# Cross-attention with the weight products QK and VO formed once per core, a DVE residual and a ring of five tiles

## The chip, the cores and the metric

The kernel runs on all 8 NeuronCores of one Trainium2 chip. Each core runs the same program on its own data, without talking to the others. The metric is the device time in microseconds of the slowest core. A core has five engines with queues of their own that meet only at semaphores: TensorE (PE, matmul), VectorE (DVE), ScalarE (ACT), GpSimd (POOL) and SyncE (SP). Here POOL does little more than issue the DMAs that cast or accumulate (its queue is called software DMA), and SP issues the plain ones (hardware DMA). Matmuls write to PSUM; ACT and DVE read it and write to SBUF.

## The reference

One decoder layer over x (2 x 8192 x 1024): a token mixer, a cross-attention into 256 memory tokens, and a SwiGLU feed-forward, each with RMSNorm before and after and a residual.

```python
h = h + rms_norm(token_mixer(rms_norm(h, n_pre_mix), ...), n_post_mix)
y = mem_cross_attention(rms_norm(h, n_pre_x), rms_norm(mem, n_mem), w_q, w_kv, w_o)
h = h + rms_norm(y, n_post_x)
h = h + rms_norm(swiglu(rms_norm(h, n_pre_ffn), w_gate, w_up, w_down), n_post_ffn)

def mem_cross_attention(h, m, w_q, w_kv, w_o):     # 4 heads of 256, 256 memory tokens
    q = (h @ w_q).reshape(B, S, 4, 256)
    k, v = jnp.split(m @ w_kv, 2, axis=-1)         # each reshaped to (B, 256, 4, 256)
    scores = jnp.einsum('bshd,bmhd->bhsm', q, k) * 256 ** -0.5
    p = jax.nn.softmax(scores, axis=-1)
    o = jnp.einsum('bhsm,bmhd->bshd', p, v).reshape(B, S, 1024)
    return o @ w_o
```

## The kernel before

Each core owns 2048 tokens of one sequence. Activations stand transposed: 128 partitions by 8 chunks (`KC`) of features, tokens along the free dimension. The program is written out by hand as five streams, `pe_prog`, `act_prog`, `dve_prog`, `pool_prog`, `sync_prog`; what stands in a stream is run in that order, and every dependence is a semaphore wait.

**Mixer** (to about 631 us). A loop over t = -1 to 14 works on blocks of 512 tokens (`NT`); the first twelve only rebuild the recurrent state, the last four (`own(t)`) give output. On the side the loop forms keys and values of the memory (`k_keys`, `k_values`, evacuated by `k_evac`) and fills TensorE's gaps with throw-away matmuls (`busy`). Its PSUM results go through two buffers of 1024 columns (`unit`, order in the list `lun`, a buffer is free when `lfree` says so). The output projection makes units Y(n, 0) and Y(n, 1) for each of 8 tiles n of 256 tokens; Y(4, 0) and later ones run behind the loop, the tail. For each Y unit ACT makes a copy and a square (`o_evac`), and DVE scales the tile (`o_post`); `h1_add` then adds it in HBM onto a copy of x, in the tensor `h1d`, with an accumulating DMA of POOL.

**Attention**. 8 tiles of 256 tokens. Three PSUM buffers (`a_unit`, order in `units`) take turns; a unit waits until the one three places before it is evacuated. For tile i: SP loads it from `h1d` (L398); ACT squares it (`a_sqx`), PE sums the squares over features with a matrix of ones (`a_pre`), ACT forms the reciprocal root (`a_rstd`), DVE multiplies gain and root in (`a_apply`, eight scalar-tensor-tensor operations). PE makes queries (`a_q`, L812, 64 matmuls), ACT evacuates them (`a_qev`); PE makes scores (`a_scores`, L822), DVE row maxima (`a_max`, L1637), ACT exponentials (`a_exp`), DVE divides (`a_norm`, L1386 with a reciprocal L1646); PE transposes (`a_trans`, L832), ACT evacuates (`a_tev`), PE multiplies with values (`a_pv`, L844), DVE evacuates (`a_vev`, L1657), PE projects (`a_out`, L856), ACT evacuates and squares (`a_oev`), PE sums (`a_post`, L801), ACT `a_prstd`, DVE scales (`a_res`, L1382), and POOL adds the result in HBM (L540). PE's loop body i holds queries of tile i+1, transposes, values and output of tile i, scores of tile i+1. POOL issues two blocks of gate or up weights per tile between the accumulating DMAs (L533; 16 blocks, each 704 KB as bf16, cast from f32), and w_down's halves (L536, L538) at the last tile's P·V and at the end of attention, since they lie on the attention's weights.

**Feed-forward**. 8 tiles of 256 tokens: 11 steps of gate and up matmuls (`f_gu`, L944, L947), 176 matmuls of down projection (`f_down`, L962), the input of the next tile loaded by SP into one of two buffers (`h2t`). The first tile's input is squared and normalised inside the attention code (`a_sqx(8)`, `a_apply(8)`).

Of the kernel before, what the change touches and what calls it, by code (L numbers as in the profile page):

```python
# [64 lines left out]
def build_program():  # L65
# [9 lines left out]
    w_q_d = din("w_q", [128, KC * D])  # L75
# [17 lines left out]
    with ExitStack() as st:  # L93
# [22 lines left out]
        qT = [None, ar.alloc([KC, NM], BF16)]  # L116
# [10 lines left out]
        qT[0] = ar.alloc([KC, NM], BF16)  # L127
# [17 lines left out]
        nmx, ssum, rcp = small[:, 0:8], small[:, 8:16], small[:, 16:24]
# [82 lines left out]
        def flat(ap):  # L228
# [20 lines left out]
        g_sq, g_st, g_sl, g_sr, g_ge, g_bn, g_vl, g_vr, g_ln, g_ws = (  # L249
            sem("g_sq"), sem("g_st"), sem("g_sl"), sem("g_sr"), sem("g_ge"), sem("g_bn"), sem("g_vl"), sem("g_vr"),  # L250
# [20 lines left out]
        f_sq, f_ys, f_st, f_ln, f_rs, f_xn, f_g, f_u, f_si, f_ac, f_dn, f_ev, f_po = (  # L271
            sem("f_sq"), sem("f_ys"), sem("f_st"), sem("f_ln"), sem("f_rs"), sem("f_xn"), sem("f_g"), sem("f_u"), sem("f_si"),
# [26 lines left out]
        for t in range(-1, NS - 1):  # L299
# [7 lines left out]
            if kv(t) is not None:  # L307
                lun.append(("K", kv(t), 0))
            if i is not None:
                lun += [("Y", 2 * i + 1, 0), ("Y", 2 * i + 1, 1)]  # L310
        lun += [("Y", n, u) for n in range(4, NMT) for u in range(2)]
# [5 lines left out]
        def lfree(u):  # L317

            kind, n, h = u
            return {"R": (l_th, 4 * n + 2 * h + 1), "I": (l_th, 4 * n + 2 * h + 2),  # L320
                    "UV": (g_ge, 2 * n + 2), "K": (k_ev, n + 1),
                    "Y": (o_ev, 2 * n + h + 1)}[kind]


        units = [("Q", 0, 0), ("Q", 0, 1), ("S", 0, 0), ("S", 0, 1)]
        for i in range(NMT):
            if i + 1 < NMT:
                units.append(("Q", i + 1, 0))
            units.append(("T", i, 0))
            if i + 1 < NMT:  # L330
                units.append(("Q", i + 1, 1))
            units += [("V", i, 0), ("V", i, 1), ("O", i, 0)]
            if i + 1 < NMT:
                units += [("S", i + 1, 0), ("S", i + 1, 1)]
            units.append(("O", i, 1))
        upos = {u: n for n, u in enumerate(units)}
        evn, on, evc, oc_ = {}, {}, 0, 0
        for u in units:
            if u[0] == "V":
                oc_ += 1  # L340
                on[u] = oc_
            else:
                evc += 1
                evn[u] = evc
# [11 lines left out]
        def sync_prog(e):  # L356
# [34 lines left out]
            for i in range(NMT):  # L391
# [3 lines left out]
                if i >= 3:  # L395
                    e.wait_ge(a_xn, KC * (i - 2))
                e.wait_ge(h1s[i % 3], 16 * (i // 3 + 1))
                e.dma_start(out=flat(xa[i % 3]), in_=h1d[i]).then_inc(a_x[i % 3], 16)  # L398
            for i in range(2):
                e.wait_ge(a_xn, KC * (NMT - 1 + i))  # L400
                e.wait_ge(h2s[i], 16)
                e.dma_start(out=flat(h2t[i]), in_=h1d[i]).then_inc(f_x[i], 16)
            for t in range(NFT):
# [4 lines left out]
                if t + 2 < NFT:  # L408
                    e.wait_ge(f_o[t % 2], 32 * (t // 2 + 1))
                    e.wait_ge(h2s[t % 2], 16 * (t // 2 + 2))  # L410
# [1420 lines left out]
```

## Time and profile before

| | us |
|---|---|
| median of 3 runs (1313.75 to 1316.02) | 1314.96 |
| the profiled execution's own time | 1314.45 |
| its span on the slowest core (cores: 1305.8 to 1312.9) | 1312.9 |
| PE busy / weight loads busy | 1146.7 / 817.6 |
| DVE busy | 797.8 |
| ACT busy | 739.1 |
| POOL busy | 89.9 |
| DMA, mean over the span | 87 GB/s |

The span runs from the first to the last instruction of a core. A matmul row's busy time holds the pipeline's latency, so one group's cost is read from its start to the start of the next group. Where a row has [x <-E], the engine was idle for x us before it and E released it. The table is an average over three stages with different limits; the stretches are told apart below.

### The profile page before, as it was taken

The numbers are of one execution on the slowest core, as the hardware profiler recorded it, in microseconds if no ns is written. First come the engines' busy times: TensorE is split into PE (matmuls) and PEld (weight loads), VectorE is DVE, ScalarE is ACT, GpSimd is POOL, SyncE is SP. The second block draws the span as 40 slices with busy tenths as digits, with TensorE's granted clock in tenths as the row PEclk, the third lists the DMA queues.
The fourth block names the chain that finished last, engine by engine and source line by source line (L and its number), as shares of the span: only waits on it lengthen the run. The fifth ranks groups of instructions, "written<-read, shape, count | busy, mean of one in ns | idle before, by whom it ended". The sixth has DMA issues, their size and how long they took to land.

```text
span 1312.9 us, 22245 instructions; the slowest of 8 cores (1305.8 to 1312.9 us)
## 1 busy us (share of the span) xinstructions
PE 1146.7 (87%) x8432; PEld 817.6 (62%) x8432; DVE 797.8 (61%) x1014; ACT 739.1 (56%) x1069; POOL 89.9 (7%) x129
## 2 busy tenths in 40 slices
PE   3577799999998887768799997979999999999995
PEld 1233344444444334446688876868888888888885
DVE  2789798988999878676555655224334343433432
ACT  3766688877878646876557675424233342423322
POOL 1001011111111210000000101000000000000000
PEclk9879898999999888899999998989999999999998
DMA  9555565325440622259749897961010101101000
GB/s 275 141 82 142 101 119 106 80 49 131 95 97 1 97 32 49 32 120 161 153 97 169 121 168 120 168 110 58 8 65 1 65 1 66 37 29 66 1 33 32
DMA packets 18504, 114.27 MB, mean 87 GB/s; under 512 B 2272, under 2 KB 2656, under 8 KB 11616
## 3 DMA queue, kind: packets, MB, share of 16 engines
q0 software_dynamic: 10944, 62.66, 30.8%
q1 hardware_dynamic: 7456, 50.19, 11.4%
q8 instruction: 69, 1.13, 0.4%
q14 instruction: 35, 0.29, 0.1%
HBM read 133.56 MB, written 33.55 MB: 127 GB/s over the span
## 4 chain that ended last, share of the span: by engine, by line
PE 54%; ACT 16%; DVE 13%; issue 10%; DMA 5%; POOL 1%; DVEq 0%; ACTq 0%; SPq 0%; POOLq 0%
ACT mem L988 14%; PE pmem L962 12%; PE pmem L947 10%; PE pmem L944 10%; PE pmem L586 7%; DVE mem L1390 4%; PE pmem L580 4%; DVE mem L1382 4%; DMA mem<-w_down 4%; PE pmem L697 3%; PE pmem L856 2%; ACT L988 2%; DVE mem L1467 2%; DVE mem L1386 1%; PE pmem L607 1%
## 5 line engine op out<-in xcount | busy, mean ns | idle before, releaser
L988 ACT ACTIVATE mem<-pmem 128x512 f32<-128x512 f32 (+7 forms) x258 | 186.2, 746 | 368.5 <-PE pmem L947 189.5
L1390 DVE SCALAR_TENSOR_TENSOR mem<-mem 128x512 f32<-128x512 f32 (+4 forms) x472 | 315.7, 737 | 56.6 <-ACT mem L988 49.6
L988 ACT ACTIVATE mem<-mem 128x512 f32<-128x512 f32 (+7 forms) x310 | 300.5, 1011 | 47.1 <-DVE mem L1390 22.6
L988 ACT ACTIVATE mem<-pmem,mem 128x256 f32<-128x256 f32 (+1 forms) x352 | 177.0, 580 | 93.4 <-PE pmem L607 42.1
L1382 DVE TENSOR_TENSOR mem<-mem,pmem 128x512 bf16<-128x512 f32 (+1 forms) x96 | 69.6, 731 | 200.4 <-ACT mem L988 199.2
L944 PE MATMUL pmem<-mem 128*128 128x256 bf16 x1408 | 182.5, 273 | 0.0
L947 PE MATMUL pmem<-mem 128*128 128x256 bf16 x1408 | 182.5, 273 | 0.0
L1382 DVE TENSOR_TENSOR mem<-mem 128x1024 f32<-128x1024 f32 (+3 forms) x85 | 140.4, 1667 | 65.1 <-ACT mem L988 63.5
L586 PE MATMUL pmem<-mem 128*128 128x512 bf16 x640 | 157.4, 403 | 16.2 <-DVE mem L1382 16.2
L962 PE MATMUL pmem<-mem 128*128 128x256 bf16 x1408 | 157.9, 274 | 7.4 <-DMA mem<-w_down 7.4
L962 PEld LDWEIGHTS pmem<-mem 128*128 128x128 bf16 x1408 | 138.6, 98 | 24.6 <-issue 7.7
L947 PEld LDWEIGHTS pmem<-mem 128*128 128x128 bf16 x1408 | 137.8, 98 | 15.9
L944 PEld LDWEIGHTS pmem<-mem 128*128 128x128 bf16 x1408 | 137.8, 98 | 15.9
L580 PE MATMUL pmem<-mem 128*128 128x512 bf16 x472 | 123.4, 419 | 18.5 <-ACT mem L988 18.5
L586 PEld LDWEIGHTS pmem<-mem 128*128 128x128 bf16 x640 | 65.0, 103 | 103.0 <-issue 39.1
L988 ACT ACT_TABLE_LOAD x69 | 88.5, 1283 | 56.7 <-PE pmem L607 30.5
L580 PEld LDWEIGHTS pmem<-mem 128*128 128x128 bf16 x472 | 49.2, 106 | 87.0 <-issue 43.4
L1467 DVE TENSOR_TENSOR_SCAN mem<-mem 128x512 f32<-128x512 f32 x64 | 77.0, 1265 | 2.8 <-DVE mem L1382 2.8
L1716 DVE TENSOR_REDUCE mem<-mem 128x256 bf16<-128x1024 bf16 x16 | 30.9, 1932 | 78.0 <-ACT mem L988 78.0
L1382 DVE TENSOR_TENSOR mem<-pmem,mem 128x1024 f32<-128x1024 f32 x40 | 48.9, 1224 | 45.1 <-PE pmem L586 41.7
L697 PE MATMUL pmem<-mem 128*128 128x256 bf16 x512 | 60.7, 280 | 13.5 <-ACT mem L988 7.9
L856 PE MATMUL pmem<-mem 128*128 128x256 bf16 x512 | 59.6, 272 | 13.6 <-ACT mem L988 8.4
(84 smaller groups left out, 852.5 us busy)
## 6 DMA issues: line engine op xcount, KB each, us to landing
h1d<-mem POOLq DMA_DIRECT2D x16, 1024.0 KB, 9.2
mem<-h1d SPq DMA_DIRECT2D x16, 1024.0 KB, 6.1
mem<-xs POOLq DMA_DIRECT2D x13, 1024.0 KB, 8.5
outp<-mem SPq DMA_DIRECT2D x16, 512.0 KB, 2.7
mem<-xs SPq DMA_DIRECT2D x6, 1024.0 KB, 22.0
mem<-w_uvg SPq DMA_DIRECT2D x3, 2048.0 KB, 12.1
mem<-w_gate POOLq DMA_DIRECT2D x8, 704.0 KB, 18.1
mem<-w_up POOLq DMA_DIRECT2D x8, 704.0 KB, 18.0
```

Of the source, the lines that this page charges most:

```text
L580: e.matmul(ps[6], lhsT=ones1024, rhs=obig, start=True, stop=True)
L586: ins = e.matmul(halves(p[:, j * NT:(j + 1) * NT]), lhsT=w_[:, k, c * 128:(c + 1) * 128], rhs=chunk(xb[t % 2], k), start=(k == 0), stop=(k ...
L697: ins = e.matmul(p[:, jj * NM:(jj + 1) * NM], lhsT=w_out[:, k, oc * 128:(oc + 1) * 128], rhs=r, start=(k == 0), stop=(k == KC - 1))
L856: ins = e.matmul(p[:, jj * NM:(jj + 1) * NM], lhsT=w_o[:, k, oc * 128:(oc + 1) * 128], rhs=oT[:, k, :], start=(k == 0), stop=(k == KC - 1))
L944: e.matmul(b[:, j * 512:j * 512 + NF], lhsT=wgH[hf][:, k, fo:fo + 128], rhs=fxn[t % 2][:, k, :], start=(k == 0), stop=(k == KC - 1))
L947: ins = e.matmul(b[:, j * 512 + NF:j * 512 + 2 * NF], lhsT=wuH[hf][:, k, fo:fo + 128], rhs=fxn[t % 2][:, k, :], start=(k == 0), stop=(k == ...
L962: ins = e.matmul(b[:, jj * NF:(jj + 1) * NF], lhsT=wd[:, k, oc * 128:(oc + 1) * 128], rhs=fact[:, k, :], start=(k == 0), stop=(k == FC - 1))
L988: return e.activation(out=out, in_=in_, func=func, **kw)
L1382: return e.tensor_tensor(out=out, in0=a, in1=b, op=op)
L1390: return e.scalar_tensor_tensor(out=out, in0=a, scalar=s, in1=b, op0=op0, op1=op1)
L1467: e.tensor_tensor_scan(out=tm[:, c, :], data0=thr[t % 2][:, c, :], data1=thi[t % 2][:, c, :], initial=state[:, c:c + 1], op0=ALU.mult, op1 ...
L1716: e.tensor_reduce(out=fsum[1 + hf], in_=fsq[:, 4 * hf:4 * hf + 4, :].rearrange("p k n -> p n k"), axis=mybir.AxisListType.X, op=ALU.add).t ...
```

## The change

Scores are x̂ W_q K^T. The new code forms the product M = W_q K^T / 16 once per core (4 heads of 1024 x 256, tile `smat`, with the norm's gain folded in) and N = V W_o once (1024 x 1024, written over w_o in place). Per tile then remain x M, softmax, and P N.

- The reciprocal root of the input norm is now per token on the partition: it scales the maxima and, as the scale operand, the exponentials. `a_tstat` sums squares with 16 matmuls of one column; `a_trstd` works on 2 columns. The tile is cast, not multiplied (`a_cast`).
- Queries, their evacuation, P·V and its evacuation go. Scores are 32 matmuls of 512 columns (L852). The transposed probabilities are evacuated by DVE.
- M units (8, each 8 matmuls, evacuated by DVE in four parts) and N units 4 to 7 (4 matmuls each, evacuated by ACT) stand in the tail; N units 0 to 3 in iteration t = 12, in place of 12 `busy` matmuls.
- DVE adds the residual in SBUF (`a_res`: a multiply and an add per half), SP stores the tile, and five buffers (`xq`) go round: tile i+5 is loaded when tile i's store has landed. One buffer of output (`yg0`) where there were two.
- POOL issues eight weight blocks at once and the other eight as `a_h2` counts 1 to 6 half residuals. w_down's first half waits for the last score.

```diff
-            for i in range(NMT):
+            for i in range(5):
...
-                if i >= 3:
-                    e.wait_ge(a_xn, KC * (i - 2))
+                if i == 3:
+                    e.wait_ge(l_u, len(lun))
                 e.wait_ge(h1s[i % 3], 16 * (i // 3 + 1))
-                e.dma_start(out=flat(xa[i % 3]), in_=h1d[i]).then_inc(a_x[i % 3], 16)
-            for i in range(2):
-                e.wait_ge(a_xn, KC * (NMT - 1 + i))
-                e.wait_ge(h2s[i], 16)
-                e.dma_start(out=flat(h2t[i]), in_=h1d[i]).then_inc(f_x[i], 16)
+                e.dma_start(out=flat(xq[i]), in_=h1d[i]).then_inc(a_x[i], 16)
+            for i in range(NMT):
+                e.wait_ge(a_h2, 2 * i + 2)
+                e.dma_start(out=h1d[i], in_=flat(xq[i % 5])).then_inc(h2s[i % 5], 16)
+                if i < 3:
+                    e.wait_ge(h2s[i], 16)
+                    e.wait_ge(h1s[(i + 5) % 3], 16 * ((i + 5) // 3 + 1))
+                    e.dma_start(out=flat(xq[i]), in_=h1d[i + 5]).then_inc(a_x[i], 16)
+                elif 4 <= i < 6:
+                    e.wait_ge(h2s[i % 5], 16 * (i // 5 + 1))
+                    e.dma_start(out=flat(h2t[i - 4]), in_=h1d[i - 4]).then_inc(f_x[i - 4], 16)
...
+            for n in range(4):
                 dst, src = (wgH, w_gate_d)[0:2] if n % 2 == 0 else (wuH, w_up_d)
...
+                for k in range(0, KC, 2):
+                    if n >= 2:
+                        e.wait_ge(a_h2, 2 * (n - 2) + k // 2 + 1)
+                    e.dma_start(out=flat(dst[n // 2][:, k:k + 2, :]),
+                                in_=src[n // 2][:, k * half:(k + 2) * half]).then_inc(f_w[n], 16)
+            e.wait_ge(a_mm, upos[("S", NMT - 1, 1)] + 1)
+            e.dma_start(out=flat(wd[:, 0:FH, :]), in_=w_down_d[0]).then_inc(f_w[4], 16)
+            e.wait_ge(a_mm, len(units))
...
+            def m_score(n):
...
+                for jj in range(4):
+                    for dd in range(2):
+                        ins = e.matmul(p[:, jj * 256:(jj + 1) * 256], lhsT=w_q[:, 2 * h + dd, (4 * q + jj) * 128:(4 * q + jj + 1) * 128],
+                                       rhs=kT[:, 2 * h + dd, :], start=(dd == 0), stop=(dd == 1))
...
+                if t == N_PRE:
+                    for n in range(4):
+                        n_value(n)
+                if i is None and kv(t) is None and t >= 0 and t != N_PRE:
                     busy(12)
...
             def a_scores(i, b):
...
+                e.wait_ge(a_xn, i + 1)
+                for g in range(2):
+                    for k in range(KC):
+                        ins = e.matmul(p[:, g * 512:(g + 1) * 512].rearrange("p (h m) -> p h m", h=2),
+                                       lhsT=xn[i % 2][:, k, b * 128:(b + 1) * 128],
+                                       rhs=smat.rearrange("p (h k) m -> p h k m", h=4)[:, 2 * g:2 * g + 2, k, :],
+                                       start=(k == 0), stop=(k == KC - 1))
...
+            def a_cast(i):
+                e.wait_ge(a_x[i % 5], 16 * (i // 5 + 1))
+                if i >= 2:
+                    e.wait_ge(a_mm, upos[("S", i - 2, 1)] + 1)
+                e.tensor_copy(out=flat(xn[i % 2]), in_=flat(xq[i % 5])).then_inc(a_xn, 1)
...
+                y, x = yg0[:, 4 * hf:4 * hf + 4, :], xq[i % 5][:, 4 * hf:4 * hf + 4, :]
+                TT(y, y, r, ALU.mult).then_inc(a_pm, 1)
+                e.wait_ge(a_pm, 2 * i + hf + 1)
+                TT(x, x, y, ALU.add).then_inc(a_h2, 1)
```

The loop bodies of iteration i, in the new file:

```python
# ACT
if i + 1 < NMT: a_exp(i + 1, 0)
if i: a_prstd(i - 1)
if i + 2 <= NMT: a_sqx(i + 2)
if i + 1 < NMT: a_exp(i + 1, 1)
a_oev(i, 0)
if i + 2 < NMT: a_trstd(i + 2)
if i == NMT - 2: a_frstd()
a_oev(i, 1)
# DVE
a_max(i + 1, 0); a_tev(i); a_norm(i + 1, 0); a_max(i + 1, 1); a_res(i - 1, 0)
a_cast(i + 2); a_norm(i + 1, 1); a_res(i - 1, 1)        # each where its tile exists
if i == NMT - 1: a_fapply()
```

Order on TensorE, one body of the attention loop before, from the queries of the next tile (L812) on; L832 transposes, L801 post statistics, L844 P·V, L792 input statistics, L856 output, L822 scores:

```order
L812 MATMUL pmem<-mem 128x256 x32
L832 MATMUL pmem<-mem 128x128 x16
L801 MATMUL pmem<-mem 128x256 x8
L812 MATMUL pmem<-mem 128x256 x32
L844 MATMUL pmem<-mem 128x256 x16
L792 MATMUL pmem<-mem 128x256 x8
L856 MATMUL pmem<-mem 128x256 x32
L822 MATMUL pmem<-mem 128x256 x16
L856 MATMUL pmem<-mem 128x256 x32
```

The same body now; L852 scores of the next tile, L863 transposes, L844 post statistics, L873 output, L827 input statistics of the tile after next:

```order
L852 MATMUL pmem<-mem 128x512 x16
L863 MATMUL pmem<-mem 128x128 x16
L844 MATMUL pmem<-mem 128x256 x8
L852 MATMUL pmem<-mem 128x512 x16
L873 MATMUL pmem<-mem 128x256 x32
L827 MATMUL pmem<-mem 128x1 x16
L873 MATMUL pmem<-mem 128x256 x32
```

The scores moved to the front of the body and into its middle, and two kinds of work are gone. On SP's queue, the attention stage before, with the semaphores that each load waits for:

```order
L398 DMA mem<-h1d 128x2048 [waits l_h,o_yr,h1s2]
L398 DMA mem<-h1d 128x2048 [waits a_xn,h1s0]
L398 DMA mem<-h1d 128x2048 [waits a_xn,h1s1]
L398 DMA mem<-h1d 128x2048 [waits a_xn,h1s2]
L398 DMA mem<-h1d 128x2048 [waits a_xn,h1s0]
L398 DMA mem<-h1d 128x2048 [waits a_xn,h1s1]
L402 DMA mem<-h1d 128x2048 [waits a_xn,h2s0]
```

And now, from the load of tile 4 on (L403 stores a tile, L407 loads tile i+5, L410 loads an input of the feed-forward):

```order
L400 DMA mem<-h1d 128x2048 [waits h1s1]
L403 DMA h1d<-mem 128x2048 [waits a_h2]
L407 DMA mem<-h1d 128x2048 [waits h2s0,h1s2]
L403 DMA h1d<-mem 128x2048 [waits a_h2]
L407 DMA mem<-h1d 128x2048 [waits h2s1,h1s0]
L403 DMA h1d<-mem 128x2048 [waits a_h2]
L407 DMA mem<-h1d 128x2048 [waits h2s2,h1s1]
L403 DMA h1d<-mem 128x2048 [waits a_h2] x2
L410 DMA mem<-h1d 128x2048 [waits h2s4]
```

Each load stands behind the store of the tile whose buffer it takes. On ACT, the end of iteration t = 12 before (the tanh of the gates, then the gelu, 128x2048):

```order
L988 ACTIVATE mem<-mem 128x1024 [waits l_cv,l_u]
L988 ACTIVATE mem<-pmem,mem 128x512 [waits l_sc,l_u]
L988 ACTIVATE mem<-pmem,mem 128x512
L988 ACTIVATE mem<-pmem,mem 128x512 [waits l_u]
L988 ACTIVATE mem<-pmem,mem 128x512
L988 ACTIVATE mem<-mem 128x2048 [waits l_gev]
```

And now:

```order
L1005 ACTIVATE mem<-mem 128x1024 [waits l_cv,l_u]
L1005 ACTIVATE mem<-pmem,mem 128x512 [waits l_sc,l_u]
L1005 ACTIVATE mem<-pmem,mem 128x512
L1005 ACTIVATE mem<-pmem,mem 128x512 [waits l_u]
L1005 ACTIVATE mem<-pmem,mem 128x512
L1005 ACTIVATE mem<-pmem 128x1024 [waits l_u] x4
L1005 ACTIVATE mem<-mem 128x2048 [waits l_gev]
```

The four copies of N units 0 to 3 stand between tanh and gelu.

## Rows read from the trace of the kernel before

**Rows 1.** Stretches: us, busy us (count) by engine, PE clock, DMA share, GB/s.
```profile
631.27:672.82 41.55, 33.09 (x283) 27.83 (x281) 22.33 (x50) 21.41 (x46) 2.83 (x4) 0.92 0.74 160
672.82:783.73 110.91, 102.25 (x963) 89.72 (x960) 64.40 (x120) 77.65 (x171) 9.85 (x15) 1.00 0.81 135
783.73:824.77 41.04, 34.07 (x298) 28.59 (x296) 18.91 (x33) 24.76 (x55) 4.46 (x7) 0.92 0.84 137
824.77:1312.90 488.13, 466.92 (x4257) 417.00 (x4254) 179.31 (x201) 161.47 (x244) 1.40 (x2) 0.98 0.19 48
```
**Rows 2.** Timeline of PE, one attention tile: start us, busy us, instructions.
```profile
717.10 3.66 PE L812 MATMUL pmem<-mem 128*128 128x256 bf16 x32
720.59 1.06 PE L832 MATMUL pmem<-mem 128*128 128x128 bf16 x16
721.52 1.03 PE L801 MATMUL pmem<-mem 128*128 128x256 bf16 x8
722.39 3.66 PE L812 MATMUL pmem<-mem 128*128 128x256 bf16 x32
...
739.27 3.66 PE L812 MATMUL pmem<-mem 128*128 128x256 bf16 x32
```
**Rows 3.** Timeline of PE in the mixer: one-column and 512-column matmuls.
```profile
209.48 0.54 PE L645 MATMUL pmem<-mem 128*128 128x1 bf16 x16
209.89 7.07 PE L655 MATMUL pmem<-mem 128*128 128x512 bf16 x32
216.79 1.89 PE L573 MATMUL pmem<-mem 128*128 128x512 bf16 x8
```
**Rows 4.** Groups by line and form, DVE, whole span: busy us, mean ns, idle before.
```profile
L1386 DVE TENSOR_SCALAR mem<-mem 128x256 bf16<-128x256 f32 x80 | 22.8, 351 | 1.9 <-DVE mem L1646 0.3
L1637 DVE TENSOR_REDUCE mem<-pmem 128x4 f32<-128x1024 f32 x16 | 18.8, 1220 | 5.1 <-PE pmem L822 5.1
...
L1386 DVE TENSOR_SCALAR mem<-mem 128x512 bf16<-128x512 f32 x40 | 16.8, 482 | 9.9 <-POOL mem L431 9.9
...
L1485 DVE CAST mem<-mem 128x512 bf16<-128x512 f32 x1 | 0.4, 428 | 0.1
```
**Rows 5.** Timeline of DVE in the feed-forward: two multiplies and two adds.
```profile
906.75 5.02 DVE L1382 TENSOR_TENSOR mem<-mem 128x1024 f32<-128x1024 f32 x4 [1.52 <-ACT mem L988]
```
**Rows 6.** ACT in the attention: output evacuation (timeline), square of a tile (by form).
```profile
732.98 1.57 ACT L988 ACTIVATE mem<-pmem,mem 128x256 f32<-128x256 f32 x4 [3.27 <-PE pmem L856]
734.43 1.04 ACT L988 ACTIVATE mem<-pmem 128x1024 bf16<-128x1024 f32 x1
...
L988 ACT ACTIVATE mem<-mem 128x2048 bf16<-128x2048 f32 x4 | 7.6, 1896 | 0.0
```
**Rows 7.** Timelines of ACT and DVE at the end of iteration 12.
```profile
487.57 3.73 ACT L988 ACTIVATE mem<-mem 128x2048 f32<-128x2048 f32 x2
...
495.79 8.92 DVE L1390 SCALAR_TENSOR_TENSOR mem<-mem 128x2048 f32<-128x2048 f32 x11 [0.93 <-ACT mem L988]
```
**Rows 8.** Timelines of ACT and DVE in the tail: Y unit, post scale.
```profile
607.58 1.92 ACT L988 ACTIVATE mem<-pmem 128x1024 f32<-128x1024 f32 x2
...
615.64 3.25 DVE L1390 SCALAR_TENSOR_TENSOR mem<-mem 128x256 f32<-128x256 f32 x8 [3.46 <-ACT mem L988]
```
**Rows 9.** DMA issues at 643, 657, 686 and 710: KB each, us to landing.
```profile
mem<-h1d SPq DMA_DIRECT2D x1, 1024.0 KB, 5.7
...
mem<-w_gate POOLq DMA_DIRECT2D x2, 704.0 KB, 10.1
...
mem<-h1d SPq DMA_DIRECT2D x1, 1024.0 KB, 14.1
...
mem<-h1d SPq DMA_DIRECT2D x1, 1024.0 KB, 15.3
```
**Rows 10.** Timeline of PE, down projection of the first feed-forward tile.
```profile
864.07 1.25 PE L962 MATMUL pmem<-mem 128*128 128x256 bf16 x10
872.73 10.61 PE L962 MATMUL pmem<-mem 128*128 128x256 bf16 x78 [7.40 <-DMA mem<-w_down]
```

More of the change, by code:

```diff
@@ L509, in pool_prog @@
             e.wait_ge(g_yb, 16)
[L510 removed]
+            e.dma_start(out=flat(w_q[:, 0:6, :]), in_=w_qt_d[:, 0:6 * D]).then_inc(c_wq, 16)
             e.wait_ge(h1c, 128)
@@ L789, in a_pre, with a_fstat @@
                     e.wait_ge(a_ln, i)
-                ins = None
+                for b in range(2):
+                    for k in range(KC):
+                        ins = e.matmul(ps[6][:, b:b + 1], lhsT=sqa[:, k, b * 128:(b + 1) * 128], rhs=ones1024[:, 0:1],
+                                       start=(k == 0), stop=(k == KC - 1))
+                ins.then_inc(a_st, 1)
+            def a_fstat():
+                e.wait_ge(a_sq, NMT + 1)
+                e.wait_ge(a_ln, NMT)
                 for k in range(KC):
@@ L834, in a_trans @@
                 ins.then_inc(a_mm, 1)
-            def a_pv(i, hf):
-                p = a_unit("V", i, hf)
-                e.wait_ge(a_ev, evn[("T", i, 0)])
-                ins = None
-                for jj in range(4):
-                    j = 4 * hf + jj
-                    h = j // 2
-                    for mc in range(2):
-                        ins = e.matmul(p[:, jj * NM:(jj + 1) * NM], lhsT=vv[:, mc, j * 128:(j + 1) * 128],
-                                       rhs=pT[:, 2 * h + mc, :], start=(mc == 0), stop=(mc == 1))
-                ins.then_inc(a_mm, 1)
             def a_out(i, hf):
                 p = a_unit("O", i, hf)
-                ins = None
+                e.wait_ge(a_te, i + 1)
                 for jj in range(4):
@@ L1215, in act_prog @@
                     k_evac(kv(t))
+                if t == N_PRE:
+                    for n in range(4):
+                        n_evac(n)
                 if i is not None:
@@ L1727, in f_post @@
                     TT(x, x, y, ALU.add).then_inc(f_po, 1)
+            for i in range(NMT):
+                if i + 1 < NMT:
+                    a_max(i + 1, 0)
+                a_tev(i)
+                if i + 1 < NMT:
+                    a_norm(i + 1, 0)
+                    a_max(i + 1, 1)
+                if i:
+                    a_res(i - 1, 0)
+                if i + 2 < NMT:
+                    a_cast(i + 2)
+                if i + 1 < NMT:
+                    a_norm(i + 1, 1)
+                if i:
+                    a_res(i - 1, 1)
+                if i == NMT - 1:
+                    a_fapply()
             for t in range(NFT):
```

376 lines of the change are left out of this document (180 added, 196 removed).

## The prediction

> **What bounds the kernel now.** I read the stretches first. From the start of the last memory-attention prologue at 631.27 us to the first feed-forward matmul at 824.77 the kernel spends 193.5 us: 41.6 of prologue and tile 0, five equal tiles in 110.9, and 41.0 from the start of iteration 6 to the feed-forward [rows 1]. In the five tiles TensorE is busy 102.3 of 110.9 us at the full granted clock (1.00, the 2.4 GHz level), VectorE 64.4, ScalarE 77.7: a tile takes 22.17 us and TensorE sets it [rows 1, 2]. The DMA share is 0.81 there and 0.84 after, so DMA is the second limit, near. The feed-forward behind it is TensorE almost without a gap, except in its first tile: its down projection stops 7.4 us for w_down and the next 78 matmuls take 10.4 us (busy 10.61 less a pipeline's 0.2) where 78 at the 0.109 us of [rows 2] take 8.5, as after a fall to the 1.2 GHz level [rows 10]. That is 9.3 us in one place. Ahead of 631 us the mixer is a chain that hops between ScalarE, VectorE and TensorE.
>
> **An attention tile, TensorE.** From starts in [rows 2]: half of the query projection (32 matmuls of 256 columns) 3.49 us, a statistics group of 8 0.87, so the 16 of P·V and the 16 of the old scores 1.75 each. 16 matmuls of 512 columns take half of 6.90, 3.45, and 16 matmuls of one column 0.41 [rows 3]. The 16 transposes take 0.93 [rows 2]. The new tile is scores 2 x 3.45, transposes 0.93, post statistics 0.87, output 2 x 3.49, input statistics 0.41: 16.1 us. Against 22.17 the query projection (6.98), P·V (1.75), the old scores (1.75), 0.46 of statistics and 1.7 of gaps go, and 6.90 of scores come.
>
> **Does another engine take over?** VectorE's in-order loop runs from one second-half score to the next: score 3.45, maximum 1.22 [rows 4] with its new 4-wide scaling and two semaphore hops 0.6, half residual 2.5 (half of the 5.02 of four such operations, [rows 5]), cast, normalisation 1.45, half residual 2.5, then ScalarE's output evacuation 2.5 (four at 1.57 and a square, [rows 6]), post statistics 0.87. The cast of 2048 is not in the trace. From 512 to 256 elements one-source operations differ by 0.131 us, and a 512 cast takes 0.428 [rows 4]: 0.428 + 6 x 0.131 = 1.2 us; at the one element a cycle of two-source work it would be 2.3. I take 1.2, the same operation being the nearest row. The loop is 16.4 us, or 17.5 with the dear cast. ScalarE, 15.5 busy a tile now, loses two evacuations of 0.96 [rows 8] and a 2048-wide one near the 1.90 of its 2048-wide square [rows 6]: 11.7 of 16 remain. The transposed evacuation moves to VectorE, 1.2 to 2.3 us, in a place where TensorE still has a score to do. I take **16.5 us a tile**, five tiles 82.5: **-28.4**. Iteration 6 to the feed-forward, walked the same way (no seventh score; the residual of tile 6 and the eight multiplies of the first feed-forward tile end last), is 33.7 without a stall: **-7.3**.
>
> **What is added ahead.** The value-output products 0 to 3 stand in iteration 12, where TensorE has a filler, but their four ScalarE copies stand between the tanh and the gelu at 487.57, and this ScalarE work is what VectorE waits for at 495.79 (0.93 us) [rows 7]. Four copies at 0.95, the wait for the first pair and one hand-over through the two PSUM buffers: 5.9, less slack: **+5.5** (from 0, if the chain has slack that I missed, to 7). In the tail eight M units of 0.87 and four N units of 0.86 are 10.4 us of TensorE; the ring of two buffers makes them wait for 1.92 us evacuations of Y units and for 3.25 us post-scales on VectorE [rows 8]. Walking the units in their order, the first score starts 17.9 us later than the first query matmul did, and the prologue after it takes 26.0 instead of 41.6, since projection, evacuation and P·V are out of its chain: **+2.3** (-3 to +7).
>
> **The first feed-forward tile.** w_down's first half is issued one tile earlier, and the second at the end of attention still has 39.3 us of gate and up matmuls before it is needed; 704 KB blocks in pairs land in 10.1 us on an idle queue [rows 9], so 2.8 MB takes about 18. The stop goes: **-9.3**.
>
> Without DMA trouble the sum is 5.5 + 2.3 - 28.4 - 7.3 - 9.3 = -37.2, a span of 1275.7.
>
> **What is late next: the tile ring.** Before, gate and up blocks were released two a tile. Now eight go at once, the other eight by the residual of tile 2, and each tile's store and the load of tile i+5 run through SP's queue one behind the other (the load waits for the store's landing). A 1 MB load takes 5.7 us alone but 14.1 to 15.3 while weight blocks run [rows 9]. 11.5 MB of blocks at 0.17 MB/us (two blocks, 1.44 MB, in 10.1 less some 1.7 of fixed time) is 68 us alone, and each MB on SP's queue costs them 6.6: busy from about 668 to 765, iterations 0 to 5 whole. Loads 14.5; a store beside casts isn't in the trace: between 5 (alone) and 14.5, I take 11.5, nearer to the load under load. Then tile 5 comes 26 us after store 0 (699 to 725; its square ends 1.1 us after TensorE wants the statistics), tile 6 at 751 (the queue itself is the bound: +9.5), tile 7 +1.5. Behind the statistics stand the second output half and the next scores. Last, the first feed-forward tile is loaded into tile 4's buffer: store 4 leaves 2 us into iteration 6, lands 5.5 later, the load runs beside w_down, 13 us, so it is there at +20.5, and ScalarE's square of it stands **ahead of** exp(7,1). From there square 1.9, exp, output evacuations, post statistics, reciprocal roots, residual 5.0 and the multiplies 3.3 are 20.8 us: 41.3 instead of 33.7, +7.6. In all **+19.7** (0 to 43).
>
> A rule weighed here: the Trainium skill ("DMA: Bandwidth & Descriptors", Queues, rings and completion order) has each DMA engine go round its queues packet by packet, which suggests an even split. The rows show 14.1 to 15.3 for 5.7 alone, a third and not a half; by the rule's half share the time is the first rival's, by the rows' third it is mine.
>
> Sum: -37.2 + 19.7 = **-17.5**, span 1295.4. The profiled run stood 1.55 us over its span and the median 0.5 over that run: 1297.5, **1297**.
>
> **Rivals.** (1) *Half share.* Store and load take about 9.6 each beside the weights (5.7 less 1.8 of fixed time, doubled, and the fixed time again): tile 5 at 718, tile 6 at 737, tile 7 at 757, all in time; only the last load costs, +19 in iteration 6, so 39.8 instead of 33.7. -37.2 + 6.1 = -31.1: 1283. For it: packets alternate, and the 10.1 us pair shows DMA engines that aren't full. Against: four loads near 14.5. (2) *Slower than before: the ring starves.* With 20 us for each transfer (SP alone has 2 MB a tile, and eight blocks stand at once where two did) tile 5 stalls 15 us, tile 6 23, the last load some 4 more than a free queue: feed-forward at 839, +14.7 - 9.3: 1320. It decides from store plus load of about 37 us; the rows give 20 to 29. (3) *VectorE is the bound:* dear cast and dear transposed evacuation, 17.5 to 17.7 us a tile, +5 to 6, partly under the ring's stalls: 1301. (4) *The silu of the first unit* waits for store 6, which shares the queues with w_down: TensorE's third buffer runs out 10.5 us in; +0 to 4, within the range. (5) *Little comes of it:* the ahead part at its dear end (14) and the ring at 33: within 0.2% of before.
>
> **How the numbers follow.** Mine with (3) and (4), 1289 to 1305: 0.48. Half share or a free ring, 1274 to 1289: 0.30. Between 1305 and 1312: 0.08. Within 0.2% (about what a measurement of this kernel can tell from no change): 0.03. Slower, by (2): 0.09. Below 1274: 0.02. So faster 0.88, same 0.03, slower 0.09. The range leaves out the lowest and the highest tenth: 1277 to 1312.
>
> **What would show it.** Right: tile period near 16.5 in iterations 1 and 2, longer in 3 and above all 4, with TensorE waiting at the one-column statistics for ScalarE's square and that for a load from h1d; SP loads of 13 to 15 us; the first feed-forward matmul some 8 us earlier than before; no wait for w_down; the gelu of iteration 12 some 5 us later. Wrong: equal tiles through iteration 5 (half share), a VectorE that is never idle (3), or a feed-forward start later than 834 us (2).

## The result and the profile after

The changed kernel takes **1311.79 us** (median of 12 runs, 1309.77 to 1314.19) against 1316.12 for the kernel before on the same chips (12 runs): a ratio of **0.997, 95% interval 0.9962 to 0.9979**. It is faster, but by 4.3 us where 17.5 were forecast. 1311.79 lies inside the range of 1277 to 1312, at its very end, in the band 1305 to 1312 that the forecast gave 0.08. Executions in which the cores of one die showed a lower granted clock are left out of every ratio below (three of the six of experiment 3, one each of 6 and 9).

The page of the profiled execution:

```profile
span 1310.8 us, 21514 instructions; the slowest of 8 cores (1293.2 to 1310.8 us)
...
PE 1124.5 (86%) x8062; PEld 779.0 (59%) x8100; DVE 807.3 (62%) x1014; ACT 718.9 (55%) x1053; POOL 83.4 (6%) x121
...
L964 PE MATMUL pmem<-mem 128*128 128x256 bf16 x1408 | 184.1, 274 | 19.3 <-DVE mem L1400 18.4
```

Of the 19.3 us that TensorE idles ahead of the gate matmuls (line 964), 18.4 are one wait. The stretches of core 0, cut at the first score (656.26), the score that opens iteration 1 (683.88), the one that opens iteration 6 (777.51) and the first feed-forward matmul (811.12), in the columns of [rows 1]:

```profile
656.26:683.88 27.62, 24.10 (x167) 14.17 (x164) 16.46 (x38) 15.50 (x46) 5.16 (x9) 0.94 0.88 179
683.88:777.51 93.63, 85.31 (x682) 59.47 (x680) 59.81 (x99) 60.93 (x154) 4.80 (x8) 0.95 0.92 184
777.51:811.12 33.61, 27.60 (x218) 20.55 (x216) 22.86 (x34) 19.52 (x49) 0.86 (x2) 0.95 0.77 180
811.12:1310.80 499.68, 467.56 (x4255) 417.21 (x4255) 181.73 (x203) 160.29 (x243) 0.20 (x1) 0.97 0.14 43
```

Against [rows 1]: the five tiles take 93.6 us instead of 110.9, iteration 6 to the feed-forward 33.6 instead of 41.0, and the feed-forward 499.7 instead of 488.1. Of what the attention saved, 11.6 us are lost in a stretch whose matmuls nobody changed. They go here (timeline of TensorE, core 0; L964 and L967 are the gate and up matmuls, and the last row of the fence is the down projection of the first feed-forward tile):

```profile
811.12 1.03 PE L964 MATMUL pmem<-mem 128*128 128x256 bf16 x8 [0.93 <-DVE mem L1408]
...
821.60 1.04 PE L967 MATMUL pmem<-mem 128*128 128x256 bf16 x8
841.04 1.86 PE L964 MATMUL pmem<-mem 128*128 128x256 bf16 x8 [18.41 <-DVE mem L1400]
842.70 1.91 PE L967 MATMUL pmem<-mem 128*128 128x256 bf16 x8
...
871.45 1.80 PE L982 MATMUL pmem<-mem 128*128 128x256 bf16 x15
```

Three gate/up units (twelve such groups of eight, 10.5 us) and one group of statistics between them (0.9 us) are made, then all PSUM pairs are full. TensorE stops 11.4 us into the feed-forward, for 18.4 us, and starts again at its 1.2 GHz level (groups of eight 1.7 us apart instead of 0.87). The down projection, which stopped for w_down before [rows 10], now starts without a wait. Who is late is read on the chain of waits (start us, us, what) and on ScalarE's timeline:

```profile
797.75 14.50 DMA h1d<-mem
812.31 0.32 SPq L410
812.72 25.37 DMA h1d<-mem
838.22 0.08 ACT L1005
```

```profile
838.22 1.28 ACT L1005 ACT_TABLE_LOAD   x1 [25.39 <-DMA h1d<-mem]
839.51 1.09 ACT L1005 ACTIVATE mem<-pmem 128x512 f32<-128x512 f32 x2
```

The first silu, ScalarE's evacuation of a gate unit (line 1371 waits for `h2s[1] >= 32`), writes its result into the buffer that tile 6 had, so it waits until **store 6 has landed**. That store waits on SP's queue: line 409 has SP wait for the landing of store 5 before it issues the load of feed-forward tile 1, and store 6 stands behind both. VectorE had finished tile 6's residual at 807.6; the store is issued at 812.7 and takes 25.4 us; the second half of w_down was issued at 810.8, and experiment 3 shows that this is why. All eight cores show this stop, 10.2 to 18.4 us long.

One core of each kernel misleads by some us ahead of the attention, since cores differ there: the core shown in the rows of before was the last of its eight. So this table takes the time of each event on all eight cores of both profiled executions, and takes the median of the eight; the first row is a time, each later one the distance to the event above:

| event (us) | before | after | change | forecast |
|---|---|---|---|---|
| tail's first 512-column statistics | 601.0 | 607.0 | +6.0 | +5.5 |
| from there to the first query matmul / score | 27.5 | 49.0 | +21.4 | +17.9 |
| from there to the opening of iteration 1 | 41.5 | 26.9 | -14.6 | -15.6 |
| iterations 1 to 5 | 110.7 | 92.2 | -18.5 | -16.3 |
| iteration 6 to the feed-forward | 42.2 | 33.6 | -8.6 | +0.3 |
| feed-forward | 487.0 | 497.7 | +10.7 | -9.3 |

### The profile page after: what moved, and what is told of

The parts are those of the page before. It is cut to its first block, busy times and chain, and to the rows that moved or that the text cites. A ratio compares the mean times of both kernels' runs of the same rounds, so it can differ in the third digit from the quotient of the medians.

```text
span 1310.8 us, 21514 instructions; the slowest of 8 cores (1293.2 to 1310.8 us)
## 1 busy us (share of the span) xinstructions
PE 1124.5 (86%) x8062; PEld 779.0 (59%) x8100; DVE 807.3 (62%) x1014; ACT 718.9 (55%) x1053; POOL 83.4 (6%) x121
## 4 chain that ended last, share of the span: by engine, by line
PE 57%; ACT 14%; DVE 11%; issue 10%; DMA 7%; POOL 1%; DVEq 0%; ACTq 0%; SPq 0%; POOLq 0%
PE pmem L982 12%; ACT mem L1005 12%; PE pmem L964 11%; PE pmem L967 11%; PE pmem L592 6%; DVE mem L1408 5%; DMA h1d<-mem 4%; PE pmem L586 4%; PE pmem L732 4%; DVE mem L1400 3%; ACT L1005 2%; DVE mem L1404 2%; PE pmem L852 1%; PE pmem L613 1%; PE pmem L873 1%
## 5 line engine op out<-in xcount | busy, mean ns | idle before, releaser
L1005 ACT ACTIVATE mem<-pmem 128x512 f32<-128x512 f32 (+5 forms) x242 | 162.0, 687 | 363.1 <-PE pmem L967 188.9
L1005 ACT ACTIVATE mem<-mem 128x512 f32<-128x512 f32 (+8 forms) x310 | 298.6, 1003 | 60.1 <-DVE mem L1408 22.6
L1408 DVE SCALAR_TENSOR_TENSOR mem<-mem 128x512 f32<-128x512 f32 (+4 forms) x408 | 289.8, 779 | 56.4 <-ACT mem L1005 55.8
L1005 ACT ACTIVATE mem<-pmem,mem 128x256 f32<-128x256 f32 (+1 forms) x352 | 181.9, 588 | 83.7 <-PE pmem L613 40.8
L964 PE MATMUL pmem<-mem 128*128 128x256 bf16 x1408 | 184.1, 274 | 19.3 <-DVE mem L1400 18.4
L1400 DVE TENSOR_TENSOR mem<-mem 128x1024 f32<-128x1024 f32 (+3 forms) x101 | 160.5, 1598 | 41.4 <-ACT mem L1005 38.1
L967 PE MATMUL pmem<-mem 128*128 128x256 bf16 x1408 | 183.3, 273 | 0.0
L592 PE MATMUL pmem<-mem 128*128 128x512 bf16 x640 | 152.1, 393 | 12.7 <-DVE mem L1400 12.7
L964 PEld LDWEIGHTS pmem<-mem 128*128 128x128 bf16 x1408 | 138.3, 98 | 36.5 <-issue 19.8
L982 PE MATMUL pmem<-mem 128*128 128x256 bf16 x1408 | 155.8, 273 | 0.0
L967 PEld LDWEIGHTS pmem<-mem 128*128 128x128 bf16 x1408 | 138.2, 98 | 16.5
L982 PEld LDWEIGHTS pmem<-mem 128*128 128x128 bf16 x1408 | 137.7, 98 | 16.0
L586 PE MATMUL pmem<-mem 128*128 128x512 bf16 x447 | 117.3, 419 | 21.6 <-ACT mem L1005 21.1
L592 PEld LDWEIGHTS pmem<-mem 128*128 128x128 bf16 x640 | 63.9, 101 | 94.9 <-issue 28.6
L586 PEld LDWEIGHTS pmem<-mem 128*128 128x128 bf16 x460 | 48.1, 106 | 85.7 <-issue 43.6
L732 PE MATMUL pmem<-mem 128*128 128x256 bf16 x512 | 64.8, 291 | 15.6 <-ACT mem L1005 9.2
L732 PEld LDWEIGHTS pmem<-mem 128*128 128x128 bf16 x512 | 52.8, 104 | 28.1 <-issue 19.1
## 6 DMA issues: line engine op xcount, KB each, us to landing
h1d<-mem SPq DMA_DIRECT2D x8, 1024.0 KB, 13.8
```

Of the source, the lines that this page charges most:

```text
L586: e.matmul(ps[6], lhsT=ones1024, rhs=obig, start=True, stop=True)
L592: ins = e.matmul(halves(p[:, j * NT:(j + 1) * NT]), lhsT=w_[:, k, c * 128:(c + 1) * 128], rhs=chunk(xb[t % 2], k), start=(k == 0), stop=(k ...
L732: ins = e.matmul(p[:, jj * NM:(jj + 1) * NM], lhsT=w_out[:, k, oc * 128:(oc + 1) * 128], rhs=r, start=(k == 0), stop=(k == KC - 1))
L964: e.matmul(b[:, j * 512:j * 512 + NF], lhsT=wgH[hf][:, k, fo:fo + 128], rhs=fxn[t % 2][:, k, :], start=(k == 0), stop=(k == KC - 1))
L967: ins = e.matmul(b[:, j * 512 + NF:j * 512 + 2 * NF], lhsT=wuH[hf][:, k, fo:fo + 128], rhs=fxn[t % 2][:, k, :], start=(k == 0), stop=(k == ...
L982: ins = e.matmul(b[:, jj * NF:(jj + 1) * NF], lhsT=wd[:, k, oc * 128:(oc + 1) * 128], rhs=fact[:, k, :], start=(k == 0), stop=(k == FC - 1))
```

## The experiments

Ratios are to the kernel before, timed beside each; the changed kernel itself stands at 0.9970. One hundredth is 13.2 us. The first four runs edit the changed kernel alone. Rows of the traces are of core 0; code is cut to the lines that matter.

**1. The silu's buffers elsewhere.**

```
-fsg = [ar.at(A_BASE + KC * NM * 4 + 2048 * r, [2, NF], F32) for r in range(2)]
+fsg = [ar.at(aw_end - 2048, [2, NF], F32), ar.at(aw_end + KC * NM * 6, [2, NF], F32)]
...
-e.wait_ge(h2s[1], 32)
+e.wait_ge(h2s[3], 16)
```

VectorE's partial sums for the next tile stay in tile 6's buffer; the wait for store 6 moves to them (`f_presum(1)`, not shown), far behind this stop.

> The two buffers of the first silu leave tile 6's residual buffer: one lies in the 2048 bytes that tile 3 left behind (the silu now waits for store 3, long landed), one in memory of its own. Theory (buffer): TensorE's stop of 18.4 us on core 0 after the third gate/up unit, and the three groups at half clock behind it (2.5 us), are only the silu's wait for the landing of store 6; both go, 19 to 21 us less than the changed kernel, about 1291 us. Rival (queues full): the wait shown is the last of several, and w_down or the load of feed-forward tile 1 stops TensorE right behind; then 0 to 6 us less.

Measured: **0.9825** (0.9803 to 0.9847), 1292.05 us; 19 us less than the changed kernel. Behind the first feed-forward matmul TensorE has no wait over 0.8 us on any of the eight cores up to 880 us, w_down's included. The buffer theory holds: one dependency that is only an overlap of memory was worth 19 us. Store 6 still takes 23.0 us here, and it no longer matters.

**2. Store 6 ahead of the load.**

```
-elif 4 <= i < 6:
-    e.wait_ge(h2s[i % 5], 16 * (i // 5 + 1))
-    e.dma_start(out=flat(h2t[i - 4]), in_=h1d[i - 4]).then_inc(f_x[i - 4], 16)
+elif i in (4, 6):
+    r = (i - 4) // 2
+    e.wait_ge(h2s[4 if r == 0 else 0], 16 * (r + 1))
+    e.dma_start(out=flat(h2t[r]), in_=h1d[r]).then_inc(f_x[r], 16)
```

> On SP's queue store 6 is put ahead of the load of feed-forward tile 1, whose wait for the landing of store 5 held it back until 812.7 us although tile 6's residual was done at 807.6. Theory (order and queue): store 6 leaves 5 us earlier and has no load ahead of it; it takes 14.5 us as store 5 did, lands near 822 to 828, and the stop shrinks from 18.4 us to 3 to 9: 9 to 15 us less. Rival (w_down alone): the store takes 25 us beside w_down wherever it stands; then 5 us less.

Measured: **0.9813** (0.9797 to 0.9828), 1290.56 us, 21 us less than the changed kernel: more than expected. SP's timeline shows both stores in one row, store 5 at 792.42 and store 6 11 us later, 803.3; the DMA issues of 802 to 804 us and POOL's timeline show why it is quick:

```profile
792.42 11.18 SPq L403 DMA_DIRECT2D h1d<-mem  x2
```

```profile
h1d<-mem SPq DMA_DIRECT2D x1, 1024.0 KB, 6.0
```

```profile
781.58 0.53 POOL L544 DMA_DIRECT2D mem<-w_down  x1 [45.16 <-PE pmem L853]
806.51 0.53 POOL L547 DMA_DIRECT2D mem<-w_down  x1 [24.41 <-PE pmem L874]
```

The store leaves before the second half of w_down is issued at 806.5, with the first about done, and lands in 6.0 us instead of 25.4. On the eight cores it takes 4.3 to 7.1 us. The expectation had the right order and a wrong duration: five microseconds on the queue were also the way out of the collision.

**3. w_down's second half behind store 6.**

```
 e.wait_ge(h2s[3], 16)
+e.wait_ge(h2s[1], 32)
 e.dma_start(out=flat(wd[:, FH:FC, :]), in_=w_down_d[1]).then_inc(f_w[5], 16)
```

> The second half of w_down is issued only when store 6 has landed; nothing else is changed. Theory (share of the DMA engines): without that casting transfer the load of feed-forward tile 1 and store 6, behind one another on SP's queue, take 5 to 6 us each instead of 23 and 25; store 6 lands near 820 to 824, the stop is 0 to 3 us, and w_down's second half lands near 845, ahead of the down projection at about 855: 15 to 21 us less. Rival (SP's queue by itself is slow there): the store still takes over 20 us, 0 to 4 us less, or slower if w_down then comes late.

Measured: **0.9822** (0.9801 to 0.9844). SP's order is as in the changed kernel and store 6 still leaves at 807.7, behind the load; but these two now land in 6.7 us (the load) and 10.1 us (the store):

```profile
mem<-h1d SPq DMA_DIRECT2D x1, 1024.0 KB, 6.7
```

```profile
h1d<-mem SPq DMA_DIRECT2D x1, 1024.0 KB, 10.1
```

```profile
820.79 1.03 PE L965 MATMUL pmem<-mem 128*128 128x256 bf16 x8 [3.21 <-DVE mem L1401]
```

A stop of 3.2 us is left on core 0, none over 0.8 us on the other seven, and the down projection starts unhindered at 848.7. So the 25.4 us are the casting transfer beside the store and not SP's queue by itself. The changed kernel's own trace agrees: on four of its cores the load ahead of store 6 was done in 6.1 to 8.9 us, and the store, from then on beside the cast alone, still took 20.8 to 25.4. Experiments 1 to 3 take the same stop away at its three links (the buffer, the order, the traffic) and agree within their intervals.

**4. Weight blocks two a tile, as before.**

```
-if n >= 2:
-    e.wait_ge(a_h2, 2 * (n - 2) + k // 2 + 1)
+b = 2 * n + k // 4
+if k % 4 == 0 and b:
+    e.wait_ge(a_h2, 2 * b)
```

> The gate and up blocks are released as in the kernel before: two at the start and two behind each tile's residual, instead of eight at once and one behind each half residual. Theory (ring of tiles): the stops at the one-column statistics (2.2 us in iteration 4, 5.0 in iteration 5) and the half clock behind them come from loads and stores of 14 to 18 us beside the eight blocks; they shrink to under 2 us, iterations 1 to 5 take 82 to 86 us instead of 93.6, and the last blocks and both halves of w_down crowd the end, so the stop for store 6 grows by 0 to 8 us: 0 to 10 us less in all. Rival (each transfer beside any block is as slow): the ring's stops stay within 1.5 us of what they are.

Measured: **0.9947** (0.9931 to 0.9963), 3 us less; the interval just touches that of the changed kernel, and the stretches below carry the reading. The ring's stops vanish altogether: in the changed kernel TensorE waited twice on core 0 at the one-column statistics (first fence), here five tiles take 82.9 us at the full clock, 16.6 a tile (second fence):

```profile
731.93 0.54 PE L827 MATMUL pmem<-mem 128*128 128x1 bf16 x16 [2.22 <-ACT mem L1005]
...
754.87 0.57 PE L827 MATMUL pmem<-mem 128*128 128x1 bf16 x16 [5.03 <-ACT mem L1005]
```

```profile
682.53:765.43 82.90, 80.94 (x682) 57.35 (x680) 60.07 (x99) 62.17 (x158) 4.22 (x8) 1.00 0.77 158
765.43:808.33 42.90, 29.12 (x219) 21.22 (x217) 22.40 (x34) 19.19 (x47) 4.01 (x8) 0.84 0.68 148
```

```profile
788.78 1.87 PE L837 MATMUL pmem<-mem 128*128 128x256 bf16 x8 [10.53 <-ACT mem L1006]
...
825.51 1.86 PE L965 MATMUL pmem<-mem 128*128 128x256 bf16 x8 [5.67 <-DVE mem L1401]
...
865.09 11.26 PE L983 MATMUL pmem<-mem 128*128 128x256 bf16 x78 [8.47 <-DMA mem<-w_down]
```

What the tiles gain, the end pays. The load of feed-forward tile 0 takes 13.8 us beside blocks, and its square, which stands ahead of exp(7,1), is late for TensorE's statistics of it: 10.5 us. The stop for store 6 is 5.7 us, smaller and not larger as expected. And the last blocks stand ahead of w_down, whose halves, issued 1.5 us apart, take 38.5 and 56.8 us, so the stop of [rows 10] is back at 8.5 us with half-clock matmuls behind it. The first and the last of these are mechanisms of the forecast that the changed kernel itself escapes; the expectation had the crowding at the end, but put its price on store 6.

The next runs all have the store order of experiment 2, so that no stop of 10 to 18 us blurs them; they are to be compared with its 0.9813.

**5. The value-output products 0 to 3 in the tail.** PE and ScalarE, the same move on both:

```
-if t == N_PRE:
-    for n in range(4):
-        n_value(n)
...
 o_pstat(5)
+n_value(0)
+n_value(1)
 m_score(2)
...
 a_tstat(0)
+n_value(2)
+n_value(3)
```

> On top of the store order of the run before (store 6 ahead of the load): the value-output products 0 to 3 leave iteration 12, where the filler stands again, and are made in the tail, two behind Y(6,0) and two behind Y(6,1). Theory (slack in iteration 12): there they put the gelu 3.9 us later but the Y units of that iteration only 1.2, so taking them out gives back 1 to 2 us, while the tail grows by 3.45 us of matmuls and two or four hand-overs, 5 to 8 us: 3 to 7 us slower than without the move. Rival (the prediction's price): iteration 12 gives back 5.5 us and the tail takes 4 to 6 more: within 1.5 us of no change.

Measured: **0.9870** (0.9855 to 0.9885), 7.5 us slower. The expectation's theory was made from one core of each kernel and fell: over all cores the tail starts at 600.9 us (median) instead of 606.6, as before the change. Iteration 12 thus gives back 5.8 us, the prediction's price. But the tail takes 9.4 us more (from there to the first score 58.1 instead of 48.7) for 3.45 us of matmuls, and the prologue 2.0 more. So the rival was right on iteration 12, and both were too low on the tail. Four products with their copies cost 6 us in iteration 12 and 9.4 in the tail. By the medians that is 5.6 us at the opening of iteration 1; the slowest core, which the time goes by, ends 7.9 us later (1295.8 against 1287.9), since the cores spread more.

**6. The statistics of tile 5 ahead of Y(6,0).**

```
-o_out(6, 0)
 o_pstat(5)
+o_out(6, 0)
```

> On top of the store order: in the tail TensorE makes the post statistics of tile 5 ahead of Y(6,0) instead of behind it; one line moves. Theory (ScalarE's order): ScalarE idles 8.4 us for these statistics until 623.4, and its reciprocal root, the square of attention tile 0 and the evacuation of Y(6,0) stand in a row behind them, for which TensorE then waits 3.94 us; made 5 us earlier they let the evacuation follow Y(6,0) at once, and the first score comes 3 to 5 us earlier: 3 to 5 us less. Rival (two buffers and the evacuations of the products on VectorE set the pace): the wait turns up at the next units, 0 to 1 us less.

Measured: **0.9788** (0.9772 to 0.9804), 3.3 us less. In the changed kernel (first two fences) ScalarE idles 8.4 us for these statistics and TensorE then waits 3.9 us for the evacuation behind them and falls to the 1.2 GHz level; with the edit (third fence) the wait is 1.3 us and the clock stays up:

```profile
623.39 0.38 ACT L1005 ACTIVATE mem<-pmem 128x256 f32<-128x256 f32 x1 [8.40 <-PE pmem L553]
```

```profile
628.04 1.86 PE L652 MATMUL pmem<-mem 128*128 128x256 bf16 x8 [3.94 <-ACT mem L1005]
629.70 4.33 PE L732 MATMUL pmem<-mem 128*128 128x256 bf16 x32
```

```profile
622.55 1.03 PE L653 MATMUL pmem<-mem 128*128 128x256 bf16 x8 [1.31 <-ACT mem L1006]
623.42 3.66 PE L733 MATMUL pmem<-mem 128*128 128x256 bf16 x32
```

By the medians of the cores the first score comes 5.7 us earlier than in experiment 2 (649.6 against 655.3), and it is 4.8 to 5.6 earlier at the openings of iterations 1 and 6 and at the feed-forward. The timed gain is smaller, and its interval overlaps that of experiment 2. Part of the difference is that the time goes by the slowest core, which ends 4.1 us earlier in the two profiled executions (1283.8 against 1287.9) where the median of the cores ends 5.5 earlier; the rest isn't settled.

**7. Four blocks at the start, three a tile.**

```
-if n >= 2:
-    e.wait_ge(a_h2, 2 * (n - 2) + k // 2 + 1)
+b = 4 * n + k // 2
+if b >= 4:
+    e.wait_ge(a_h2, (2 * (b - 4)) // 3 + 1)
```

> On top of the store order: four blocks of gate and up weights at the start instead of eight, then three a tile instead of two. Theory (ring): store 0 and the load of tile 5 meet fewer blocks, the stops at the one-column statistics in iterations 3 to 5 (2.4, 1.6 and 1.3 us in the run with the store order alone) shrink by 2 to 5 us, and the blocks still end ahead of w_down, so no stop of 10.5 us before the last tile as with two a tile: 2 to 5 us less. Rival (three blocks and 2 MB of tiles a tile are more than the DMA engines move): the stops move one or two tiles later and the blocks run into w_down: 0 to 5 us more.

Measured: **0.9853** (0.9836 to 0.9869), 5.3 us slower. The medians of the cores don't show it: iterations 1 to 5 take 90.1 us (90.6 in experiment 2), and the feed-forward starts at 805.7 (807.1). The slowest core shows part of it: it ends at 1291.0 us against 1287.9, although the profiled run was the fastest of its four. The cores fall into two groups. On four of them the load of tile 5 takes 6.2 to 7.4 us, and these end at 1277.8 to 1281.8; on the other four it takes 12.9 to 13.9, and they end at 1288.8 to 1291.0 (all eight of experiment 2: 1283.3 to 1287.9). The stops move as the rival said, from iterations 3 and 4 into 4 and 5 (on core 0 3.2 us at 749 and 1.3 at 769). Whether the load alone parts the groups isn't tested; what the run does show is that a time that goes by the slowest core gains nothing from this pacing.

**8. All sixteen blocks at once.** With the edit of experiment 6 too, so it is to be compared with 0.9788.

```
-if n >= 2:
-    e.wait_ge(a_h2, 2 * (n - 2) + k // 2 + 1)
```

> On top of the store order and the earlier statistics of tile 5 in the tail: all sixteen blocks of gate and up weights are issued at once, none waits for a residual. Theory (share of the DMA engines): 11.5 MB of casts stand ahead for some 68 us, store 0 and the load of tile 5, then store 1 and the load of tile 6, take their 12 to 20 us as before but the stops in iterations 3 to 5 come earlier and grow by 0 to 5 us together, while the blocks end some 20 us sooner, so that stores 3 to 6 and the load of the first feed-forward tile run in 5 to 6 us: within 3 us of the run without this edit. Rival (the ring starves when blocks are unpaced): tile 5 and tile 6 come 8 us late each, 10 us or more slower.

Measured: **0.9791** (0.9778 to 0.9805), no difference. Store 0, the load of tile 5, store 1 and the load of tile 6 take 12.0, 14.1, 16.1 and 13.5 us at the median of the cores, and 12.2, 13.7, 15.7 and 13.9 in experiment 6, where eight blocks go at the start. The rival falls: a ring transfer pays for running beside casts, not for how many are queued.

**9. The three edits that helped** (1, 2 and 6 together; no edit of its own).

> The three edits that helped in one kernel: the silu's buffers out of tile 6's, store 6 ahead of the load of feed-forward tile 1, and the post statistics of tile 5 ahead of Y(6,0). Theory: the first two remove the same stop, so together they give no more than one of them: as the run with store order and statistics, 1287 us, within 1.5 us. Rival (a few us of the wait for store 6 are left on some cores with the store order alone): 2 to 4 us less.

Measured: **0.9785** (0.9772 to 0.9798), 1285.21 us: the same as experiment 6, so 1 and 2 remove one and the same stop. This is the best version: 2.15% under the kernel before, 24 us under the changed one by the ratios.

## Why the prediction promised too much

Point by point, in its own order; "forecast" and "measured" as in the table above.

**Ahead of the attention: mechanism right, 4 us short.** Iteration 12 was priced at +5.5 and measured +6.0, and experiment 5 gets 5.8 back. The tail was priced at 17.9 and measured 21.4. The walk through the units had the evacuations and post scales, but not that ScalarE waits 8.4 us for the statistics of tile 5, which TensorE makes only behind Y(6,0) (experiment 6). The prologue's 26.0 was 26.9.

**The attention tile: right.** 16.5 us a tile were forecast (the old tile's gaps, given as 1.7 us, are 2.0 by the rows, which changes nothing in the sum); the ring without its stops gives 16.6 (experiment 4). The cast of 2048 elements, taken at 1.2 against a bound of 2.3, and the transposed evacuation measured

```profile
774.95 1.22 DVE L1658 CAST mem<-mem 128x2048 bf16<-128x2048 f32 x1
...
783.19 1.22 DVE L1687 COPY mem<-pmem 128x2048 bf16<-128x2048 bf16 x1
```

so the third rival (VectorE sets the tile) falls.

**The ring's stops: right in kind and size.** Tiles 5 to 7 were priced at 12.1 us, and stops and their clock cost 92.2 - 82.9 = 9.3 at the median. Loads of 14.0 and 15.2 us stand where 14.5 was taken; the stores, taken at 11.5, took 13.0, 18.3 and 21.5. The even split that the first rival worked out would have given 9.6 for each and equal tiles through iteration 5; no ring transfer of tiles 5 and 6 was that quick. The DMA queues of core 0 show the shares (queue 0 carries the casts, queue 1 SP's transfers; packets, MB, share of the engines' time): store 0 beside the blocks between 704 and 711 us (first fence), store 5 beside w_down's first half between 804 and 808 (second fence):

```profile
q0 software_dynamic: 181, 0.88, 78.1%
q1 hardware_dynamic: 91, 0.75, 26.0%
```

```profile
q0 software_dynamic: 31, 0.70, 84.2%
q1 hardware_dynamic: 31, 0.25, 15.6%
```

The round packet by packet that the prediction took from the Trainium skill ("DMA: Bandwidth & Descriptors", Queues, rings and completion order) agrees with the second fence: 31 packets each. But one of w_down's carries 22 KB and one of SP's 8 KB, so SP's transfer gets 16% of the time and 26% of the bytes: equal turns were not equal shares. Beside the blocks SP got one packet to two, and 26% of the time. In neither place was it a half.

The rate of the blocks was also misread: 10.1 us for two blocks [rows 9] is the median of 8.6 and 11.5, and the second landed 12.0 us after the first was issued. By that row w_down's half takes some 22 us (an estimate) and not 18; it took 19 to 27.

**The last load: wrong place, 7.6 us too dear.** It was to run beside w_down and take 13 us. It was issued at 784.5, w_down's first half only at 787.8, and the gate and up blocks had landed; it took 4.9 us (the DMA issues of 784 to 786 us):

```profile
mem<-h1d SPq DMA_DIRECT2D x1, 1024.0 KB, 4.9
```

Experiment 4, where blocks do run beside it, shows the stop that the prediction described, at 10.5 us.

**w_down: right.** -9.3 was forecast, its wait is gone, and with the silu's stop out of the way (experiment 2) the feed-forward takes 478.7 us, 8.3 less than before.

**The silu of the first unit: the step that failed.** The prediction named it, as its fourth rival: "TensorE's third buffer runs out 10.5 us in; +0 to 4, within the range". The 10.5 us of three units are exact (the statistics between them make it 11.4). The "+0 to 4" is not, and in the sum itself the wait stood at nothing: removing it gives 19 to 21 us (experiments 1 to 3). The prediction shows no working for it; a store that leaves when its residual is ready and takes the 11.5 to 14.5 us of the ring would fit it. Both fail. SP first waited for the landing of store 5 and issued the load of feed-forward tile 1, 5.1 us; and beside a w_down half of 2.8 MB the store took 25.4 us. From a residual at 807.6 to the landing that would have caused no stop, 819.7, there were 12.1 us; it took 30.5, and the difference is the stop of 18.4.

The terms together, from the table: up to iteration 1 the forecast was 5.0 us too low, in the tiles 2.2 too high, in the last tile 8.9 too high, and in the feed-forward 20.0 too low, 19.0 of which are the silu's stop (497.7 against 478.7 in experiment 2): 13.9 us net, where the timed medians differ from the forecast by 13.2 (-4.3 against -17.5). That the time still lies in the range is luck: the last load's error of 8.9 us made up for near half of the failed step. Nor was it the fifth rival ("little comes of it"), which had the ring at 33 us. Without the failed step the same working would have been 5 to 7 us too cautious.

## What to carry to other kernels

A buffer that is reused across a phase boundary is an edge from the last store of the old phase to the first write of the new one: list these edges, and for each walk the queue that carries the store, waits of other transfers included, up to its landing. When a large transfer is about to be issued, anything small that somebody waits for should leave before it: 5 us earlier on the queue were worth 21. And where stops are few us, compare medians over all cores, and the slowest core too, since the time goes by it: one core of each kernel put the cost of iteration 12 at 1.2 us instead of 6, and the medians alone missed 3 us of experiment 7.

## What the runs showed of the hardware

A 1 MB transfer on SP's queue was quick when it ran ahead of a casting one of 2.8 MB, and landed about when the cast did when it came behind. In experiment 2 store 6 was issued 1.8 to 3.2 us ahead of w_down's second half and took 4.3 to 7.1 us on the eight cores. The load of feed-forward tile 1 behind it was issued 0.2 to 0.6 us ahead of the cast on three cores and took 6.4 to 8.3; on the other five it was issued 0.2 to 1.7 us behind it, took 24.5 to 27.1, and landed 0.2 to 0.4 us after it. Store 5 of the changed kernel, issued 9.1 to 11.4 us behind the first half, took 11.2 to 14.5 us and landed 1.1 to 1.6 us after it on all eight cores. Being issued first was not enough with another transfer ahead on its own queue: on three cores of the changed kernel store 6 was issued 0.1 to 1.4 us ahead of the cast, right behind the load, and took 20.8 to 25.4. Without the cast, the load and the store together took 6.7 and 10.1 us (experiment 3, core 0).

The length of the casting queue was no part of it: stores 0 and 1 and the two loads behind them took 12 to 16 us (medians of the cores) with eight blocks issued at the start and with sixteen. And a casting transfer stretches too: w_down's half took 19 to 27 us alone on its queue, while the two halves took 38.5 and 56.8 us where they were issued 1.5 us apart behind the last blocks (experiment 4).
